# Down products of the preceding group placed ahead of the picking of an odd group's rows

## The chip, the cores and the metric

The kernel runs on one core of one Trainium2 chip. The metric is the device time of one execution in microseconds (us): the median of three runs before the change was 1136.89 us, between 1133.93 and 1136.96 us. In what follows PE is TensorE, DVE is VectorE, ACT is ScalarE, POOL is GpSimd, and SP is SyncE, whose queue here issues the weight loads.

## What is computed

The reference is one layer of a hybrid trunk over 384 tokens (128 context, 256 latent) of width 1024: a Mamba-2 group and an RWKV-7 group in parallel, and then a hierarchical mixture of experts. Only that last part matters here. All is float32.

```python
# t: (384, 1024); 32 experts in 4 groups, two chosen per token; D_EXPERT = 256
gates = jnp.sum(jax.nn.one_hot(expert_id, N_EXPERTS, dtype=jnp.float32) * top_w[..., None], axis=1)
hid = jax.nn.silu(jnp.einsum('td,edf->tef', t, w_gate)) * jnp.einsum('td,edf->tef', t, w_up)
out = jnp.einsum('tef,efd->td', hid * gates[..., None].astype(hid.dtype), w_down)
```

## The kernel before

Each expert gets a chunk of 64 rows, and two experts form a group of 128 rows; the 32 experts make NG = 16 groups, n = 0 to 15. Tokens that an expert gets beyond 64 go into overflow groups, from number 16 on, which a loop of its own handles behind the others; on these inputs it ran once. A group needs 3 MB of weights for each of its two experts: gate and up (4 MB in all for the group) and down (2 MB). Weights are held twice, for even groups (b = 0) and odd groups (b = 1), and not more.

The work of one group n on the engines:

- Its rows, channel-major, come into PSUM banks 0 and 1 in one of two ways. For odd groups, and for overflow groups, `rows_T` (L1239) picks them by 24 f32 matmuls (x48 in the trace) of the tokens with a 0/1 matrix `pick`. For even groups from 2 on, `gathered_T` (L1250) transposes rows that POOL gathered by an indirect DMA (8 products). Group 0 is picked too. DVE's `rows_copy` (L1302, copy at L1306) takes them to SBUF, which releases `gate_up`.
- `gate_up` (L1258, products at L1265): 16 matmuls of 64 columns against 512 (the trace shows each f32 matmul as two, so x32), two experts side by side in the array, in PSUM bank 2 + b. ACT takes the silu (L1324), DVE multiplies (`hidden_mul`, L1312).
- `hidden_T` (L1269, products at L1274): two transposes into bank 4; DVE's `hidden_copy` (L1314, copy at L1318) takes them to SBUF.
- `down_proj` (L1277, products at L1285): 8 matmuls (x16 in the trace) into banks 5 and 6. It waits for `hidden_copy` of its group, for `expert_out` of the group before, and for its down weights. DVE's `expert_out` (L1332, L1336) weighs the result; POOL stores it by an indirect DMA (`scatter_rows`, L1347).

`select` (L1289, L1295 and L1299) makes the next matrix `pick` on DVE. The matrix has one buffer, so a selection waits behind the `rows_copy` that shows that the last picking is done, and each picking waits by `sel_ok` for its own selection.

The order on PE is written out by hand in `pe_group` (L2015). For a group n it is: gate/up of n, hidden transposes of n - 1, rows of n + 1 (picked where n is even, transposed where n is odd), down products of n - 1. Groups 0 to 14 go through `pe_group`, groups 2 to 13 in a loop of six rounds. Behind group 14's turn stand, by hand: picking for overflow group 16, hidden transposes of 14, gate/up of 15, down of 14, hidden transposes and down of 15, and then the overflow loop.

The order on DVE for a group n (L2796): `hidden_copy` of n - 1, `hidden_mul` of n, the gates of n - 1 (L1330), `rows_copy` of n + 1, `select` where n is even, `expert_out` of n - 1.

The order on SP (L1500): for n = 2 to 15, the gate/up weights of n + 1 (issued once gate/up n - 1 is through), then the down weights of n (issued once down n - 2 is through); then in the overflow loop gate/up and down weights of group 16. POOL stores the rows of each group in turn, and ahead of each even one of the first twelve gathers rows for the group four later.

Of the kernel before, what the change touches and what calls it, by code (L numbers as in the profile page):

```python
# [106 lines left out]
def program(nc, a, out):  # L107
    ctx = ExitStack()
    with ctx:
# [3 lines left out]
        def sem(name):  # L113
            return ctx.enter_context(nc.semaphore(name))
# [305 lines left out]
        def block_of(p):  # L420
            return (R, p) if p < 3 else (R + 1 + (p - 3) // 4, (p - 3) % 4)
# [715 lines left out]
        GU_LOADS, DN_LOADS = (4, 8), 2  # L1137
# [39 lines left out]
        dn_in = [sem("down_loaded_0"), sem("down_loaded_1")]  # L1177
# [40 lines left out]
        def late(n, at_least):  # L1218
            return not isinstance(n, int) or n >= at_least
# [19 lines left out]
        def rows_T(pe, n, chosen=None):  # L1239

            pe.wait_ge(sel_ok, n + 1 if chosen is None else chosen)
            if late(n, 1):
                pe.wait_ge(xt_rd, n)
            for k in range(KT):
                for j in range(NTILE):
                    mm = pe.matmul(ps[:, k // 4, P * (k % 4):P * (k % 4) + P], h2[:, j, P * k:P * k + P], pick[:, j, :],  # L1246
                                   start=(j == 0), stop=(j == NTILE - 1))
            mm.then_inc(xt_ps, 1)

        def gathered_T(pe, n, landed):  # L1250

            pe.wait_ge(xg_in, landed)
            pe.wait_ge(xt_rd, n)
            for k in range(KT):
                mm = pe.transpose(ps[:, k // 4, P * (k % 4):P * (k % 4) + P], xg[:, P * k:P * k + P], ident[:, :])
            mm.then_inc(xt_ps, 1)

        def gate_up(pe, n, b, before=2):  # L1258
            pe.wait_ge(xt_rd, n + 1)
            if late(n, 2):  # L1260
                pe.wait_ge(hid_ok, n - (before - 1))
            for k in range(KT):
                for x in range(2):
                    h = slice(CH * x, CH * x + CH)
                    mm = pe.matmul(ps[h, 2 + b, :], xgT[:, b, k, h], gate_up_tile(b, x, k), start=(k == 0),  # L1265
                                   stop=(k == KT - 1), tile_position=(0, CH * x), skip_group_check=True)
            mm.then_inc(gu_ps, 1)

        def hidden_T(pe, m, b):  # L1269
            pe.wait_ge(hid_ok, m + 1)  # L1270
            if late(m, 1):
                pe.wait_ge(ht_rd, m)
            for k in range(2):
                mm = pe.transpose(ps[:, 4, P * k:P * k + P], hid[:, b, P * k:P * k + P], ident[:, :])  # L1274
            mm.then_inc(ht_ps, 1)

        def down_proj(pe, m, b, taken=None):  # L1277
            pe.wait_ge(ht_rd, m + 1)
            if late(m, 1):
                pe.wait_ge(yg_ok, m if taken is None else taken)  # L1280
            for c in range(2):
                for k in range(2):
                    for x in range(2):
                        h = slice(CH * x, CH * x + CH)
                        mm = pe.matmul(ps[h, 5 + c, :], hidT[:, b, k, h], wdn[b][x][:, k, BLK * c:BLK * c + BLK],  # L1285
                                       start=(k == 0), stop=(k == 1), tile_position=(0, CH * x), skip_group_check=True)
            mm.then_inc(dn_ps, 1)
# [365 lines left out]
        def _(pe):  # L1653
# [122 lines left out]
            for i in range(6):  # L1776
                n, j = Z_N[i // 3], i % 3
# [122 lines left out]
            for t in range(RT):  # L1900
                n, col = block_of(t)
# [50 lines left out]
            for k, j in steps:  # L1952
# [6 lines left out]
                for c in range(2):  # L1959
                    first = 0 if j else 5 + c  # L1960
# [54 lines left out]
            def pe_group(i, b, first=False):  # L2015
                n = i * 2 + b
                pe.wait_ge(gu_in[b], i * (16 * GU_LOADS[b]) + 16 * GU_LOADS[b])
                gate_up(pe, n, b)
                if not first:
                    hidden_T(pe, n - 1, 1 - b)  # L2020
                if b == 0:
                    rows_T(pe, n + 1, i + 2)
                else:
                    gathered_T(pe, n + 1, i * 16 + 16)
                if not first:
                    pe.wait_ge(dn_in[1 - b], i * (16 * DN_LOADS) + 16 * DN_LOADS * b)
                    down_proj(pe, n - 1, 1 - b)

            rows_T(pe, 0)
            for b in range(2):  # L2030
                pe_group(0, b, first=(b == 0))
            with pe.Fori(1, NG // 2 - 1) as i:
                for b in range(2):
                    pe_group(i, b)
            pe_group(NG // 2 - 1, 0)
            n = NG - 1
            rows_T(pe, NG, NG // 2 + 2)
# [842 lines left out]
```

## Time and profile before

| | |
|---|---|
| median of three runs | 1136.89 us (1133.93 to 1136.96) |
| the profiled execution | 1122.73 us, of which the span of instructions is 1120.8 us |
| PE busy | 1045.0 us (93%) |
| DVE busy | 590.1 us (53%) |
| ACT busy | 341.6 us (30%) |
| POOL busy | 156.0 us (14%) |
| granted TensorE clock, mean | 0.975 |
| bytes moved by DMA | 207.37 MB, 185 GB/s over the span |

Times of the trace count from the span's first instruction. The span is 1.9 us shorter than the execution's own time. Shares of the whole span are means over stages that differ: the stage of the experts runs from about 829 us to the end, and in it the DMA engines move more than twice their mean rate. "Releaser" is what ended an engine's idle time; the number ahead of it is how long it was idle.

### The profile page before, as it was taken

What the parts mean: (1) busy time and instruction counts of PE and PEld (TensorE: products, weight loads), DVE (VectorE), ACT (ScalarE), POOL (GpSimd) and SP (SyncE); (2) the same over time, 40 slices, a digit from 0 to 9 for tenths busy, and PEclk for the clock granted to TensorE, in tenths of its full rate; (3) what the DMA queues carried; (4) which work ended last, traced back from release to release, by engine and by line L of the source; (5) the groups of instructions that cost most, each with busy time, mean ns of one, the idle gap of its engine ahead of it and who ended that gap; (6) DMA issues with size and microseconds to landing.
All of it is one profiled execution on the core that took longest, in us unless ns stands there. A gap on an engine that the chain in (4) does not pass through costs nothing.

```text
span 1120.8 us, 33483 instructions
## 1 busy us (share of the span) xinstructions
PE 1045.0 (93%) x14964; PEld 643.3 (57%) x14964; DVE 590.1 (53%) x1306; ACT 341.6 (30%) x798; POOL 156.0 (14%) x212
## 2 busy tenths in 40 slices
PE   5999999999998999999999999979999989899895
PEld 4555447666665666676767666665674434444443
DVE  3354005678856666575667666533673333323346
ACT  4222112544443445444545445332330000000002
POOL 7000000122031213030302303000021111101010
PEclk9999999999998999989999998989999989989999
DMA  9955558664111202111120211134399999999883
GB/s 346 354 191 193 202 182 263 185 172 128 28 52 37 79 25 72 41 48 51 39 70 29 70 29 32 32 116 119 156 402 367 416 414 413 412 415 412 331 328 146
DMA packets 87262, 207.37 MB, mean 185 GB/s; under 512 B 15177, under 2 KB 26996, under 8 KB 82519
## 3 DMA queue, kind: packets, MB, share of 16 engines
q1 hardware_dynamic: 78788, 190.08, 46.0%
q10 hardware_dynamic: 4787, 11.13, 3.3%
q0 software_dynamic: 3552, 4.13, 1.0%
q8 instruction: 112, 1.84, 0.7%
q14 instruction: 23, 0.19, 0.0%
HBM read 196.95 MB, written 16.48 MB: 190 GB/s over the span
## 4 chain that ended last, share of the span: by engine, by line
PE 78%; DMA 11%; DVE 4%; issue 3%; ACT 1%; SPq 1%; POOL 0%; ACTq 0%; DVEq 0%; POOLq 0%; PEldq 0%
PE ps L1709 17%; DMA ring_a<-in_moe_w_up 9%; PE ps L1265 7%; PE ps L568 6%; PE ps L632 6%; PE ps L1782 4%; PE ps L1962 3%; PE ps L550 2%; PE ps L1285 2%; PE ps L1668 2%; PE ps L1863 2%; PE ps L482 2%; PE ps L600 2%; PE ps L1246 1%; PE ps L558 1%
## 5 line engine op out<-in xcount | busy, mean ns | idle before, releaser
L1709 PE MATMUL ps<-hT,ring_a 128*128 128x384 f32 x624 | 209.3, 489 | 2.8 <-DVE hT L2406 1.8
L1709 PEld LDWEIGHTS ps<-hT,ring_a 128*128 128x128 f32 x624 | 115.9, 190 | 82.4 <-issue 7.2
L1324 ACT ACTIVATE um_a<-ps 128x256 f32<-128x256 f32 x17 | 6.5, 385 | 264.3 <-PE ps L1265 264.3
L1265 PE MATMUL ps<-ring_a,um_a 128*64 128x512 f32 x288 | 71.0, 650 | 15.2 <-DMA ring_a<-in_moe_w_up 13.7
L2498 DVE SCALAR_TENSOR_TENSOR um_a<-ps,mum,um_a 128x252 f32<-128x252 f32 (+1 forms) x162 | 57.3, 409 | 50.7 <-ACT um_a L2169 49.6
L568 PEld LDWEIGHTS ps<-ring_a 32*32 32x32 f32 x6144 | 62.4, 106 | 36.7 <-issue 23.6
L568 PE MATMUL ps<-ring_a 32*32 32x32 f32 x6144 | 70.8, 195 | 7.4 <-issue 7.3
L1318 DVE COPY um_a<-ps 128x256 f32<-128x256 f32 x17 | 7.2, 424 | 112.0 <-PE ps L1274 112.0
L1246 PE MATMUL ps<-scratch,misc 128*128 128x128 f32 x528 | 61.0, 276 | 1.5 <-DVE misc L2833 1.5
L1246 PEld LDWEIGHTS ps<-scratch,misc 128*128 128x128 f32 x528 | 59.8, 192 | 3.9 <-issue 3.1
L1265 PEld LDWEIGHTS ps<-ring_a,um_a 128*64 128x64 f32 x288 | 22.4, 150 | 62.7 <-issue 58.3
L1265 PE MATMUL ps<-misc,um_a 128*64 128x512 f32 x128 | 56.5, 593 | 1.9 <-DVE um_a L1306 1.4
L632 PE MATMUL ps<-ring_a,mixm 128*128 128x512 f32 x96 | 54.1, 645 | 0.0
L1571 POOL TENSOR_SCALAR_AFFINE_SELECT mixm<-mixm 128x512 f32<-128x512 f32 x24 | 17.7, 763 | 231.9 <-DMA mixm<-decay_sum_rows 231.9
L2169 ACT ACTIVATE um_a<-ps,mum 128x384 f32<-128x384 f32 x27 | 15.7, 581 | 102.5 <-PE ps L1709 102.5
L1013 DVE COPY_PREDICATED ring_a<-lvl,ps 128x128 f32<-128x128 int32 x96 | 26.6, 277 | 35.2 <-PE ps L568 35.2
L1349 POOL DMA_INDIRECT expert_rows<-um_a,tab x16 | 16.4, 1022 | 180.6 <-DVE um_a L1336 180.6
L985 DVE TENSOR_TENSOR ring_a<-ps,tri 128x512 f32<-128x512 f32 x48 | 30.6, 679 | 15.8 <-PE ps L550 15.8
L831 ACT ACTIVATE ring_a<-ps 128x128 f32<-128x128 f32 x96 | 26.4, 277 | 40.1 <-PE ps L568 38.6
L1306 DVE COPY um_a<-ps 128x1024 f32<-128x1024 f32 x17 | 20.8, 1225 | 29.6 <-issue 25.5
L1587 POOL TENSOR_SCALAR misc<-misc,pv,kam 128x768 f32<-128x768 f32 x8 | 7.9, 984 | 195.1 <-ACT misc L791 195.1
L1285 PE MATMUL ps<-ring_a,um_a 128*64 128x512 f32 x144 | 32.8, 598 | 0.7 <-DVE um_a L1318 0.7
(466 smaller groups left out, 1993.6 us busy)
## 6 DMA issues: line engine op xcount, KB each, us to landing
ring_a<-in_w_ada SPq DMA_DIRECT2D x9, 2048.0 KB, 10.8
ring_a<-in_w_in SPq DMA_DIRECT2D x9, 2048.0 KB, 8.5
ring_a<-in_moe_w_gate SPq DMA_DIRECT2D x18, 1024.0 KB, 12.4
ring_a<-in_moe_w_up SPq DMA_DIRECT2D x18, 1024.0 KB, 14.5
ring_a<-in_moe_w_down SPq DMA_DIRECT2D x18, 1024.0 KB, 15.7
ring_a<-in_w_out SPq DMA_DIRECT2D x59, 256.0 KB, 2.7
misc<-in_moe_w_gate SPq DMA_DIRECT2D x16, 512.0 KB
misc<-in_moe_w_up SPq DMA_DIRECT2D x16, 512.0 KB
```

What stands on the lines that cost most here:

```text
L568: mm = pe.matmul(ps[r, 2 * s + 1, m:m + 32], lhs[r, h, d, :], rhs[r, h, d, :], start=True, stop=True, tile_position=(32 * q, 32 * q), skip ...
L632: pe.matmul(ps[:, 7, :], src, mamba_w[n % RING], start=(k == 0), stop=(k == last)).then_inc(half_ps, 1)
L831: act.activation(yc[s].rearrange("p h d c -> p (h d c)"), ps[:, 2 * s + 1, 0:P], ACT.Copy).then_inc(yl_ok, 1)
L985: ins = dve.tensor_tensor(gk[p][:, h].rearrange("p d a t -> p (d a t)"), src, tri[:, :, :].rearrange("p i t -> p (i t)"), ALU.mult)
L1013: dve.copy_predicated(xc[s], level_mask(l, False), ps[:, 2 * s + 1, P:2 * P].rearrange("p (h d q) -> p h d q", h=2, d=2)).then_inc(x_ok, 1)
L1246: mm = pe.matmul(ps[:, k // 4, P * (k % 4):P * (k % 4) + P], h2[:, j, P * k:P * k + P], pick[:, j, :], start=(j == 0), stop=(j == NTILE - 1))
L1265: mm = pe.matmul(ps[h, 2 + b, :], xgT[:, b, k, h], gate_up_tile(b, x, k), start=(k == 0), stop=(k == KT - 1), tile_position=(0, CH * x), s ...
L1285: mm = pe.matmul(ps[h, 5 + c, :], hidT[:, b, k, h], wdn[b][x][:, k, BLK * c:BLK * c + BLK], start=(k == 0), stop=(k == 1), tile_position=( ...
L1709: mm = pe.matmul(ps[:, t % 4 if isinstance(t, int) else t, 0:T], slot(n)[:, k, P * c:P * c + P], hT[:, k, :], start=(k == 0), stop=(k == K ...
L1782: mm = pe.matmul(ps[:, i % 4, :], hT[:, k, P * j:P * j + P], slot(n)[:, k, :], start=(k == 0), stop=(k == KT - 1))
L1962: mm = pe.matmul(ps[:, 2 * j + c, :], um_a[:, k, P * j:P * j + P], wout_tile(k)[:, BLK * c:BLK * c + BLK], start=(k == first), stop=(k == ...
L2498: ins = dve.scalar_tensor_tensor(dst, src, mum[:, m, t:t + 1], dst, ALU.mult, ALU.add)
```

## The change

Inside `pe_group`, for even groups that are not the first, the wait for the preceding group's down weights and its down products move ahead of the picking of the next group's rows. For odd groups the order stays as it was, written with constants in place of `1 - b`. Waited-for values are the same.

```diff
                 if not first:
                     hidden_T(pe, n - 1, 1 - b)
                 if b == 0:
+                    if not first:
+                        pe.wait_ge(dn_in[1], i * (16 * DN_LOADS))
+                        down_proj(pe, n - 1, 1)
                     rows_T(pe, n + 1, i + 2)
                 else:
                     gathered_T(pe, n + 1, i * 16 + 16)
-                if not first:
-                    pe.wait_ge(dn_in[1 - b], i * (16 * DN_LOADS) + 16 * DN_LOADS * b)
-                    down_proj(pe, n - 1, 1 - b)
+                    pe.wait_ge(dn_in[0], i * (16 * DN_LOADS) + 16 * DN_LOADS)
+                    down_proj(pe, n - 1, 0)
```

## Rows read from the trace of the kernel before

**Rows 1.** Busy time by stretch: length, engines, granted clock, DMA share, GB/s.

```profile
core 0: us, PE busy (x) PEld busy (x) DVE busy (x) ACT busy (x) POOL busy (x), PEclk, DMA share, GB/s
836.00:850.00 14.00, 12.59 (x83) 8.08 (x80) 5.34 (x20) 0.39 (x1) 2.11 (x3) 1.00 0.98 389
...
852.00:1056.00 204.00, 189.88 (x1013) 89.03 (x1014) 67.80 (x108) 5.00 (x13) 19.82 (x19) 0.96 1.02 411
1056.00:1064.00 8.00, 8.00 (x56) 5.36 (x55) 3.86 (x10) 0.00 (x0) 0.00 (x0) 1.00 0.41 165
```

**Rows 2.** The chain that ended last, in the expert stage: start us, us, what.

```profile
893.49 22.24 DMA ring_a<-in_moe_w_up
...
916.00 10.01 PE ps L1265 x32
...
927.36 20.14 DMA ring_a<-in_moe_w_up
...
1045.26 8.51 PE ps L1265 x32
1053.76 0.37 PE ps L1274 x2
1054.13 5.36 PE ps L1246 x48
1059.49 3.58 PE ps L1285 x16
1063.08 5.55 PE ps L1246 x48
...
1068.85 7.02 PE ps L1265 x32
```

**Rows 3.** Timeline of PE, gate/up 6, 8, 9, 10, 14: start, us, [idle before].

```profile
916.00 9.98 PE L1265 MATMUL ps<-ring_a,um_a 128*64 128x512 f32 x32 [3.56 <-DMA ring_a<-in_moe_w_up]
...
947.72 7.09 PE L1265 MATMUL ps<-ring_a,um_a 128*64 128x512 f32 x32 [0.73 <-DMA ring_a<-in_moe_w_up]
...
964.34 0.61 PE L1265 MATMUL ps<-misc,um_a 128*64 128x512 f32 x1 [0.22 <-DMA misc<-in_moe_w_up]
...
980.63 10.09 PE L1265 MATMUL ps<-ring_a,um_a 128*64 128x512 f32 x32 [4.38 <-DMA ring_a<-in_moe_w_up]
...
1045.26 8.51 PE L1265 MATMUL ps<-ring_a,um_a 128*64 128x512 f32 x32 [3.58 <-DMA ring_a<-in_moe_w_up]
```

**Rows 4.** Busy time by stretch, behind the waits of gate/up 6 and 14.

```profile
916.00:922.00 6.00, 6.00 (x16) 1.77 (x18) 0.00 (x0) 0.00 (x0) 0.00 (x0) 0.51 1.03 409
...
1044.70:1048.20 3.50, 2.94 (x8) 1.00 (x10) 0.00 (x0) 0.00 (x0) 0.00 (x0) 0.51 1.03 410
```

**Rows 5.** Timeline of group 14's turn on PE and DVE.

```profile
1053.97 5.52 PE L1246 MATMUL ps<-scratch,misc 128*128 128x128 f32 x48
...
1059.58 1.23 DVE L1306 COPY um_a<-ps 128x1024 f32<-128x1024 f32 x1 [3.46 <-issue]
...
1061.64 0.88 DVE L1299 SCALAR_TENSOR_TENSOR scratch<-scratch 128x128 f32<-128x128 f32 x3
...
1063.12 1.23 DVE L1336 TENSOR_TENSOR um_a<-ps,pair 128x1024 f32<-128x1024 f32 x1 [0.61 <-PE ps L1285]
```

**Rows 6.** Timeline of PE, behind group 0's copy and in the overflow group.

```profile
843.52 0.61 PE L1265 MATMUL ps<-misc,um_a 128*64 128x512 f32 x1 [1.41 <-DVE um_a L1306]
...
1094.02 1.51 PE L1285 MATMUL ps<-ring_a,um_a 128*64 128x512 f32 x6 [0.70 <-DVE um_a L1318]
```

**Rows 7.** Down loads L1236 of groups 11 and 13: issue times; issue to landing.

```profile
L1236 SPq DMA_DIRECT2D um_a<-in_moe_w_down x1: 471/471/471, 1000.5 to 1000.5; - x1
...
DMA to landing us min/median/max: 11.3/14.8/18.4
...
L1236 SPq DMA_DIRECT2D um_a<-in_moe_w_down x1: 472/472/472, 1030.0 to 1030.0; - x1
...
DMA to landing us min/median/max: 13.2/17.1/21.0
```

## The prediction

> **What bounds the kernel now.** Only the expert stage at the end is touched, so I first cut the span into stretches [rows 1]. From 852 to 1056 us the DMA engines are busy all the time (share 1.02, 411 GB/s), while TensorE is busy for 189.88 of 204 us. Between 1056 and 1064 us the DMA share falls to 0.41 with TensorE busy for 8.00 of 8.00 us. So there are two regimes: a loop in which weights arrive at a fixed rate, and a tail from about 1054 us in which TensorE is the bound.
>
> Next the chain that ended last [rows 2]. In the loop it goes from the load of one even group's gate/up weights to that group's products, to the next even group's load; neither a down product nor a picking of rows is on it. At 1045.26 us it turns to TensorE: gate/up of group 14 (8.51 us), hidden transposes 0.37, picking for group 15 (5.36), down of group 13 (3.58), picking for overflow group 16 (5.55), gate/up 15 (7.02), down 14, and so on to the end. Everything in the tail stands end to end, with no wait inside the three pieces that the change permutes.
>
> Third, where TensorE waits in the loop [rows 3]: for weights, at the even groups, up to 4.38 us. Gate/up 6, 10 and 14 came after waits of 3.56, 4.38 and 3.58 us and took 9.98, 10.09 and 8.51 us; gate/up 8 after 0.73 us took 7.09 us. The granted clock tells why [rows 4]: 0.51 in 916 to 922 us and again in 1044.7 to 1048.2 us. The engine sat idle before it fell, and the lower of its two levels (1.2 of 2.4 GHz) cost 2.9, 3.0 and 1.4 us.
>
> **The change part by part.** Nothing is added or removed: the same instructions, waits and DMAs. In each even group from 2 to 14 (seven of them; group 0 has no predecessor) the 8 down products (x16 in the trace) of the group before move ahead of the 24 products (x48) that pick the next group's rows. Two covers go.
>
> First, the down products need hidden_copy of VectorE, which starts after the hidden transposes. Before, the picking (5.52 us) stood over it [rows 5]. In the overflow loop the same pair stands bare, and TensorE waits 0.70 us [rows 6]. Cost: 0.7 us per even group.
>
> Second, the next gate/up needs rows_copy, 1.23 us on VectorE after the last picking product. Before, the down products stood over it: the copy starts at 1059.58 and they run from 1059.4 to 1063.1 us [rows 5]. In group 0, which has nothing between, TensorE waits 1.41 us [rows 6]. Cost: 1.4 us in groups 2 to 12.
>
> Together 0.7 + 1.4 = 2.1 us per even group; over groups 2 to 12, 6 x 2.1 = 12.6 us of TensorE time. **This is covered by the waits for weights.** Groups 2 and 4 put gate/up 6 back by 4.2 us against a wait of 3.56 us: it starts 0.7 us later, without the idle time, so at the full clock, 7.1 instead of 9.98 us, and ends 2.2 us earlier than now. Gate/up 8: 2.2 earlier plus 2.1 is even, its 0.73 us wait remains. Gate/up 10: delayed by 2.1, less the 0.2 that gate/up 9 waits, against 4.38. Gate/up 12: its predecessor ends up to 3.0 us earlier (clock), so it too is met. Gate/up 14: 2.1 against 3.58, 1.5 us of waiting left. If the cover were gone, the whole 12.6 us would be paid.
>
> Do the weights come at the same times? SP's queue issues in the same order; what moves is when its waits end. Down weights of odd groups wait for the moved products, so they are issued up to 4.7 us earlier (5.4 - 0.7). Gate/up loads of even groups wait for even gate/up products, up to 3 us earlier by the clock; those of odd groups for odd gate/up products, up to 2.1 us later or less. With loads taking 18 to 22 us from issue to landing [rows 2, 7] at 411 GB/s [rows 1], some 7 MB stand in the queue, and a shift of 2 us cannot empty it. So 0, bounded by the largest shifts, -3 and +2.1 us. The moved products also need their own weights sooner: group 13's second half landed at 1030.0 + 21.0 = 1051.0 us, group 11's at 1000.5 + 18.4 = 1018.9 us [rows 7]; they would be wanted at about 1053 and 1021 us. Met, with 2 us to spare: 0, and 0 to 1 us if DMA is slower.
>
> On VectorE, expert_out of the odd group's rows (0.61 us of waiting now, [rows 5]) queues behind rows_copy and select, so its rows are stored by POOL about 4 us later (picking 5.4 us + copy and selection 3.0, less the 0.6 that it waits now, and with the down's 3.6 taken off). The next down products and the next row gather come over 7 us later: nobody waits. SP, POOL and ACT get no instruction more.
>
> **The tail (group 14).** Here there are no weights to wait for. Group 14's picking is followed by another picking, for group 16, and that needs not only rows_copy but select: from 1059.58 (copy) to the end of the third L1299 at 1061.64 + 0.88 = 1062.52 us, 2.94 us [rows 5]. Before, the down of group 13 covered this with 0.5 us to spare. Now it is bare: 2.94 plus the step there and back of 0.2 us, rounded to 3.2 us; bounds 2.9 and 3.5. With the 0.7 us before the down, the tail grows by 3.9 us.
>
> Against that, gate/up 14 after a short wait only: 8.5 down to 7.1 us, -1.4 us; bounds 0 (clock still falls) and -1.4.
>
> And the new hole of 3.2 us on TensorE in front of the second picking is of the size that let the clock fall: the clock was at 0.51 behind waits of 3.56 and 3.58 us [rows 3, 4] and 1.00 over the stretch that holds the wait of 1.41 us [rows 1, 6]. No row has 3.2 us; it is nearest to 3.56 us. Price from rows 3: 1.4 to 3.0 us, 0 if it stays up; I take 2.2, the middle. The Trainium skill (TensorE: Matmul & The Clock Gate, HAM oscillation) says that idle gaps between groups of matmuls put the array back to its halved clock each time; here rows 3 and 4 agree for the long waits, and by that rule alone this hole costs, while an ungated clock would make it free.
>
> The sum: 0.7 + 3.2 - 1.4 + 2.2 = +4.7 us on the path. The profiled execution took 1122.73 us (span 1120.8 us), so 1127.4 us for a like one. The timed runs lie higher, median 1136.89 (1133.93 to 1136.96); I put the same difference on the median: 1136.89 + 4.7 = **1141.6 us**. If those runs are longer because weights come slower, waits at gate/up 14 are longer, the 1.4 us isn't given back, and it is nearer +6.
>
> **The rivals.**
> *As forecast* (chance 0.55): DMA absorbs the loop, the tail pays: from +3.5 to +6.9 us (3.9 + 3.0, nothing given back).
> *The clock stays up in the hole* (0.18): 3.9 - 1.4 = +2.5 us, 1139.4. For it: 3.2 us is shorter than any wait after which it fell.
> *The loop is a chain of latencies, not of bandwidth* (0.12), the case on the other side. The chain reads as a load issued at 893.49 us, gate/up at 916.00, the next load issued at 927.36 [rows 2]. If a load's landing follows from its issue, the 2.9 + 3.0 + 1.4 = 7.3 us that gate/up 6, 10 and 14 give back come off the end, while the new stalls lie beside the chain: 3.9 - 7.3 = -3.4 us, 1133.5, or -1.2 us with the clock's fall in the tail. It decides as soon as the DMA queues run empty before the load is issued; the share of 1.02 speaks against it.
> *Nothing covers the loop* (0.08): 12.6 + 3.9 = +16.5 us, 1153.4. The Trainium skill (Perfetto Trace Analysis, Matmuls) asks that the evacuation of one group of products overlap the next group's; the change gives up just that overlap. Rows 5 and 6 agree on the price, but the waits of rows 3 leave it room.
> *No difference* (0.07): the tail's end is set by something later than TensorE, such as the overflow group's weights, which would be issued some 5 us sooner: 1136.9. The chain shows no such wait.
>
> **How the numbers follow.** A measurement of this kernel tells about 0.3%, 3.4 us, from no change. Slower by more: nearly all of the forecast (0.51) and the exposed loop (0.08), 0.59. Faster: half of the latency chain with its noise, 0.07. Within: 0.34. The range leaves out the exposed loop and half of the latency chain: from 1134.5 (-2.4) to 1145.5 us (+6.9 and some scatter of the runs).
>
> **What the profile of the changed kernel would show.** Waits of TensorE for hidden_copy, 0.7 us x7, and for rows_copy, 1.4 us x6, where now there are none; shorter waits for weights at gate/up 6, 10 and 14, and 7.1 us instead of 8.5 to 10 for them; landing of the last even gate/up load within a microsecond of now, measured from the stage's start; one hole of 3 us ahead of the last picking of the loop, with the granted clock at 0.5 behind it; the DMA hole from 1056 us shorter. The prediction is wrong if the waits for weights keep their length, if the weights land earlier, or if the tail's products find another cover.

## The result, and the profile after

Twenty runs of each kernel give a median of 1138.91 us after (1131.53 to 1144.53) and 1133.7 us before (1128.91 to 1137.18). The ratio is 1.0044, with a 95% interval from 1.0026 to 1.0061: slower by 5.0 us, between 3.0 and 6.9 us. Forecast were +4.7 us and 1141.6 us; the time lies in the range, and the sign is the one forecast. The 2.7 us between 1138.91 and 1141.6 come from the base: over twenty runs the kernel before has a median 3.2 us below that of the three runs on which the forecast was put.

The profiled execution took 1142.25 us after and 1122.73 us before. That difference of 19.5 us must not be laid on the change. The stage of the experts begins, for this purpose, where SP issues its first weights. From SP's timeline of the kernel after (start, us, engine, line, what):

```profile
814.92 0.35 SPq L1475 DMA_DIRECT2D mixm<-in_final_norm_w  x1
...
1072.45 0.37 SPq L1236 DMA_DIRECT2D hT<-in_moe_w_down  x1
...
1076.76 0.37 SPq L1228 DMA_DIRECT2D ring_a<-in_moe_w_gate  x1
```

And of the kernel before:

```profile
800.18 0.35 SPq L1475 DMA_DIRECT2D mixm<-in_final_norm_w  x1
...
1063.12 0.37 SPq L1236 DMA_DIRECT2D hT<-in_moe_w_down  x1
...
1067.09 0.37 SPq L1228 DMA_DIRECT2D ring_a<-in_moe_w_gate  x1
```

Of the 19.5 us, 14.7 arise ahead of the stage, in code that is the same in both; single executions of one kernel lie some 0.5% to either side of its median. Counted from the first row of each, the stage took 320.67 us before and 325.53 us after, **+4.86 us**, which agrees with the timed runs. All comparisons below count from the stage's start.

| from the stage's start, us | before | after | difference |
|---|---|---|---|
| gate/up 14 begins | 245.08 | 245.88 | +0.80 |
| gate/up 14 to gate/up 15 | 23.52 | 27.58 | +4.06 |
| gate/up 15 to gate/up 16 | 15.98 | 15.98 | 0 |
| gate/up 16 to the end | 36.09 | 36.09 | 0 |

So in this execution groups 0 to 13 took 0.80 us more than before, and group 14's turn 4.06 us more. How little the loop lost is seen in PE's waits, by what ended them, from 855 to 1100 us of the kernel after (us in total, times, longest us):

```profile
PE ps L1265 <- DVE um_a L1306: 9.6, 7, 1.4
PE ps L1265 <- DMA ring_a<-in_moe_w_up: 5.5, 3, 2.8
PE ps L1285 <- issue: 3.9, 7, 0.6
PE ps L1246 <- DVE scratch L1299: 3.1, 1, 3.1
```

The same view of the kernel before had none for the two copies in the loop, and for the weights:

```profile
PE ps L1265 <- DMA ring_a<-in_moe_w_up: 13.7, 5, 4.4
```

Both copies stand bare now: `rows_copy` 1.4 us a time (one of the seven is group 0's, which [rows 6] had already), `hidden_copy` 0.56 us a time, seven times. The waits for weights shrank by 8.2 us. What is left of them, and group 14's turn, in PE's timeline of the kernel after (answers to [rows 3, 5]):

```profile
995.45 7.09 PE L1265 MATMUL ps<-ring_a,um_a 128*64 128x512 f32 x32 [1.76 <-DMA ring_a<-in_moe_w_up]
...
1028.75 1.08 PE L1265 MATMUL ps<-ring_a,um_a 128*64 128x512 f32 x4 [2.79 <-DMA ring_a<-in_moe_w_up]
...
1049.05 0.64 PE L1265 MATMUL ps<-misc,um_a 128*64 128x512 f32 x1 [1.37 <-DVE um_a L1306]
...
1060.80 7.04 PE L1265 MATMUL ps<-ring_a,um_a 128*64 128x512 f32 x32
...
1068.76 0.61 PE L1285 MATMUL ps<-hT,um_a 128*64 128x512 f32 x1 [0.56 <-issue]
...
1072.35 5.62 PE L1246 MATMUL ps<-scratch,misc 128*128 128x128 f32 x48
...
1081.05 7.18 PE L1246 MATMUL ps<-scratch,misc 128*128 128x128 f32 x48 [3.08 <-DVE scratch L1299]
```

These are gate/up 10, 12, 13 and 14, the down of 13 and the two pickings. Gate/up 14 has no wait and takes 7.04 us, where it took 8.51 behind 3.58 us. Between the two pickings, which before had the down of 13 between them, TensorE is idle for 3.08 us. The chain that ended last of the kernel after (start, us, what) goes through VectorE at that place, where that of before stayed on TensorE [rows 2]:

```profile
1028.75 8.78 PE ps L1265 x32
...
1060.96 6.87 PE ps L1265 x32
1067.83 0.37 PE ps L1274 x2
1068.20 0.56 issue
...
1078.07 1.23 DVE um_a L1306
...
1079.40 0.69 DVE scratch L1295 x3
...
1080.39 0.62 DVE scratch L1299 x2
1081.01 0.04 issue
1081.05 7.18 PE ps L1246 x48
```

The granted clock around the hole, from the busy times by stretch of the kernel after (length, engines, clock, DMA share, GB/s; answers to [rows 1, 4]):

```profile
1070.70:1078.70 8.00, 7.27 (x57) 5.78 (x52) 0.63 (x1) 0.00 (x0) 0.00 (x0) 1.00 1.00 379
1077.90:1080.90 3.00, 0.07 (x1) 0.00 (x0) 2.76 (x8) 0.00 (x0) 0.00 (x0) 1.00 1.05 360
1081.00:1084.30 3.30, 3.25 (x15) 3.25 (x16) 1.13 (x1) 0.00 (x0) 0.96 (x1) 0.50 1.02 421
1084.40:1088.00 3.60, 3.60 (x35) 3.60 (x34) 0.00 (x0) 0.00 (x0) 0.00 (x0) 1.00 1.02 426
```

The clock is at its upper level in the hole (idle), falls to 0.50 for the 3.3 us behind it (15 products where the next 3.6 us hold 35), and is back. The first row is the stretch that answers to 1056 to 1064 us of before: DMA share 1.00 where it was 0.41. The down weights of 15 are issued 5.4 us earlier, counted from the stage's start.

The 4.06 us, piece by piece, from start to start: gate/up 14 -1.47; idle ahead of the down +0.56; the hole +3.08; the first picking occupies 5.62 instead of 5.36 us, as its last products have nothing behind them that overlaps, +0.26; the second picking up to gate/up 15 is 7.33 instead of 5.70 us, +1.63 (1.56 of it is what the picking itself takes longer than at the full clock, 7.18 against 5.62).

### The profile page after: what moved, and what is told of

It is laid out like the page before. It is cut to its first block, busy times and chain, and to the rows that moved or that the text cites. A ratio compares the mean times of both kernels' runs of the same rounds, so it can differ in the third digit from the quotient of the medians.

```text
span 1140.5 us, 33483 instructions
## 1 busy us (share of the span) xinstructions
PE 1054.2 (92%) x14964; PEld 651.4 (57%) x14964; DVE 590.3 (52%) x1306; ACT 342.5 (30%) x798; POOL 156.4 (14%) x212
## 4 chain that ended last, share of the span: by engine, by line
PE 79%; DMA 7%; issue 7%; DVE 5%; ACT 1%; SPq 1%; POOL 0%; ACTq 0%; DVEq 0%; POOLq 0%; PEldq 0%
PE ps L1709 17%; PE ps L1265 8%; PE ps L568 6%; DMA ring_a<-in_moe_w_up 6%; PE ps L632 6%; PE ps L1782 4%; PE ps L1962 3%; PE ps L550 2%; PE ps L1285 2%; PE ps L1668 2%; PE ps L1863 2%; PE ps L482 2%; PE ps L600 2%; PE ps L708 1%; PE ps L558 1%
## 5 line engine op out<-in xcount | busy, mean ns | idle before, releaser
L1265 PE MATMUL ps<-ring_a,um_a 128*64 128x512 f32 x288 | 65.3, 607 | 7.0 <-DMA ring_a<-in_moe_w_up 5.5
L1246 PE MATMUL ps<-scratch,misc 128*128 128x128 f32 x528 | 63.3, 281 | 4.6 <-DVE scratch L1299 3.1
L985 DVE TENSOR_TENSOR ring_a<-ps,tri 128x512 f32<-128x512 f32 x48 | 30.6, 679 | 16.6 <-PE ps L550 16.5
L1285 PE MATMUL ps<-hT,um_a 128*64 128x512 f32 x64 | 28.9, 595 | 5.3 <-issue 3.9
```

Source lines behind the costliest of these rows:

```text
L985: ins = dve.tensor_tensor(gk[p][:, h].rearrange("p d a t -> p (d a t)"), src, tri[:, :, :].rearrange("p i t -> p (i t)"), ALU.mult)
```

## The experiments

Each edit is made in the kernel named. Where products of the identity matrix are added (`keep_warm`, each shown twice in the trace), they write PSUM bank 7, which nobody reads there. Where a ratio is given, it is against the kernel before on the same chip, with its 95% interval; 0.001 is 1.1 us. "14 to 15" is the time from the start of gate/up 14 to that of gate/up 15.

**The two halves apart.** e1_loop_only has the new order in groups 2 to 12 and the old one in group 14, where `i` is a plain integer:

```diff
                 if b == 0:
-                    if not first:
+                    if not first and not isinstance(i, int):
                         pe.wait_ge(dn_in[1], i * (16 * DN_LOADS))
                         down_proj(pe, n - 1, 1)
                     rows_T(pe, n + 1, i + 2)
+                    if not first and not (not isinstance(i, int)):
+                        pe.wait_ge(dn_in[1], i * (16 * DN_LOADS))
+                        down_proj(pe, n - 1, 1)
```

> The new order in groups 2 to 12 only; group 14, the last even one, keeps the old order. Against the kernel before. Theory (weights cover the loop, the tail pays): the 12.6 us of new waits disappear in the waits for weights, so between -1.4 and +1 us, 0 as the likeliest; in the trace no hole of 3 us ahead of the picking for group 16. Rival (nothing covers the loop, the tail is free): +4 to +5 us, as the whole change. Rival (chain of latencies in the loop): -5 to -7 us, because gate/up 6 and 10 run at the full clock.

e2_last_only is the same edit with the two conditions exchanged: the old order in the loop, the new one in group 14 alone.

> The new order in group 14 only; groups 2 to 12 keep the old one. Theory: the tail pays 0.7 us ahead of the down and 3.1 us ahead of the picking for group 16, and 1.5 to 3 us for the clock that falls in that hole: +5 to +7 us, 5.5 the likeliest, nothing given back at gate/up 14. Rival (the loop pays): 0 to +1 us.

Measured: the loop alone 0.9978 [0.9947, 1.0009], which is -2.5 us (-6.0 to +1.0), and group 14 alone 1.0034 [1.001, 1.0059], which is +3.8 us (+1.1 to +6.7), less than the +5 to +7 expected of it. Together they make +1.4 us where the whole change has +5.0; with these intervals that is no contradiction. PE's timeline of e1_loop_only at gate/up 14, and then that of e2_last_only at gate/up 14 and the second picking:

```profile
1056.24 7.09 PE L1265 MATMUL ps<-ring_a,um_a 128*64 128x512 f32 x32 [1.48 <-DMA ring_a<-in_moe_w_up]
```

```profile
1058.25 7.09 PE L1265 MATMUL ps<-ring_a,um_a 128*64 128x512 f32 x32 [3.57 <-DMA ring_a<-in_moe_w_up]
...
1078.55 5.62 PE L1246 MATMUL ps<-scratch,misc 128*128 128x128 f32 x48 [3.07 <-DVE scratch L1299]
```

In e1_loop_only 14 to 15 took 22.11 us, 1.41 less than before, and gate/up 14 began 0.65 us later than before if both count from gate/up 0 (ahead of that, this execution had lost 3.3 us to a fall of the clock in the router's part, outside the change). The wait of 1.48 us at gate/up 14 is the 1.5 us of the prediction. The execution gave its gain back at the end: its down of 16 took 5.27 us instead of 3.7 behind a fall of the clock, and its silu of 16 came 1.3 us late, of which more below. So the loop's six turns show no loss, and the loss is in group 14. In e2_last_only 14 to 15 took 26.07 us: the hole is there, but the clock stayed up both behind the wait of 3.57 us and behind the hole. The lengths of idle time are those after which it fell in the kernels before (3.58) and after (3.08). Gate/up 14 began at 247.30 us from the stage's start, 2.2 us later than in the kernel before, although the loop is the same in both: so much do two executions differ there.

**The hole filled.** e3_after_warm is the kernel after with 13 products of the identity in the hole:

```diff
             n = NG - 1
+            keep_warm(pe, ps[:, 7, 0:P], 13)
             rows_T(pe, NG, NG // 2 + 2)
```

> The changed kernel with 13 products of the identity (2.9 us, PSUM bank 7, read by nobody) in the hole ahead of the picking for group 16. They leave the hole's length and keep TensorE active in it. Theory: the 48 records of that picking take 5.6 us instead of 7.18, so 1.5 us less than the changed kernel, +3 to +4 us against the kernel before. Rival (the clock is no part of it): the same as the changed kernel, +5.

Measured: 1.0016 [0.9993, 1.004]. PE's timeline of e3_after_warm:

```profile
1061.89 3.07 PE L467 MATMUL ps<-ident 128*128 128x128 f32 x26
...
1065.13 5.62 PE L1246 MATMUL ps<-scratch,misc 128*128 128x128 f32 x48 [0.17 <-DVE scratch L1299]
```

The picking starts no earlier, but takes 5.62 instead of 7.18 us; 14 to 15 is 26.02 us, 1.56 less than after, and the stage 323.96 us, 1.57 less. Everything else stood still, so the clock's fall costs just these 1.6 us where it happens, and the wait for the selection is the other 3. That the filling kept the clock up isn't shown by one execution, as in e2_last_only it stayed up in the empty hole too. The timed runs, +1.8 us (-0.8 to +4.5) against the +3 to +4 expected and the +5.0 of the change, point the same way and don't settle it.

**The second picking put elsewhere.** e4_after_pick_late is the kernel after with the picking for group 16 moved behind gate/up 15, so that `select` has that time:

```diff
-            rows_T(pe, NG, NG // 2 + 2)
             hidden_T(pe, n - 1, 0)
             pe.wait_ge(gu_in[1], NG // 2 * 16 * GU_LOADS[1])
             gate_up(pe, n, 1)
+            rows_T(pe, NG, NG // 2 + 2)
```

> The changed kernel with the picking for group 16 moved behind gate/up 15, so that gate/up 15 and not the picking follows the picking for group 15. Theory (the hole of 3.1 us comes from the selection in front of that second picking, and the clock's fall from the hole): the hole shrinks to about 1.0 us, what rows_copy leaves behind the hidden transposes, the picking takes 5.5 us at the full clock; 2.1 us and up to 1.5 us less than the changed kernel: +1 to +2 us against the kernel before. Rival (the tail is bound by something else, such as the down product's 0.7 us or DMA): the same as the changed kernel, +5.

Measured: 1.001 [0.9978, 1.0042]. PE's timeline of e4_after_pick_late:

```profile
1063.45 5.62 PE L1246 MATMUL ps<-scratch,misc 128*128 128x128 f32 x48
1068.91 0.38 PE L1274 MATMUL ps<-ident,um_a 128*128 128x128 f32 x2
1070.49 0.61 PE L1265 MATMUL ps<-misc,um_a 128*64 128x512 f32 x1 [1.20 <-issue]
```

The 3.08 us are gone; what is late next is `rows_copy`, for which gate/up 15 waits 1.20 us. Gate/up 14 to 16 takes 40.28 us, against 43.56 after and 39.50 before, and the stage 323.34 us, 2.2 less than after (gate/up 14 began 1.1 us later in it). The timed +1.1 us (-2.5 to +4.7) lies in the expected +1 to +2. So it is the selection, and not the copy alone, that made group 14 dear, as the prediction had it.

**The cover, without the new order.** e5_before_delay is the kernel before, with ten products of the identity (2.2 us) behind the picking of groups 2 to 12. It costs TensorE about as much in each even group as the new order does, and moves nothing.

```diff
                 if b == 0:
                     rows_T(pe, n + 1, i + 2)
+                    if not first and not isinstance(i, int):
+                        keep_warm(pe, ps[:, 7, 0:P], 10)
```

> The kernel before, its order untouched, with 10 products of the identity (2.2 us) behind the picking in groups 2 to 12: the same time on TensorE as the change's waits in the loop, without its reordering. Theory (TensorE has that room in the loop, whatever it is spent on): -1.4 to +1 us against the kernel before; the waits for weights shrink by about 12 us in all, counting the slower products. Rival (the room comes from down weights asked for earlier, which this kernel doesn't do): +3 us or more.

Measured: 1.0012 [0.9991, 1.0033]. PE's waits of e5_before_delay, and then its ACT's timeline at the end:

```profile
PE ps L1265 <- DMA ring_a<-in_moe_w_up: 6.1, 3, 3.1
```

```profile
1097.31 0.37 ACTq L2352 DMA_DIRECT2D um_a<-expert_rows  x1
...
1099.76 0.38 ACT L1324 ACTIVATE um_a<-ps 128x256 f32<-128x256 f32 x1 [17.18 <-issue]
```

13.2 us of added work (6 x 2.2) moved the start of gate/up 14 from 245.08 to 245.49 us only, and the waits for weights from 13.7 to 6.1 us, by 7.6 and not by the expected 12. The timed +1.4 us (-1.0 to +3.7) doesn't tell the expected -1.4 to +1 from the rival's +3 or more; the start of gate/up 14 does. 14 to 15 took 22.06 us, as gate/up 14 again ran in 7.04 us. But of these 1.46 us nearly all was given back at the end: from gate/up 16 on it took 37.57 instead of 36.09 us. The two rows of ACT tell where. The silu of group 16 starts 1.6 us after its gate/up is through (at 1098.14 us), since ACT first waits for the stored rows of group 15 and then issues the loads of `expert_rows`. In the kernel before, ACT's timeline has

```profile
1089.54 0.37 ACTq L2350 DMA_DIRECT2D um_a<-expert_rows  x1
...
1091.99 0.38 ACT L1324 ACTIVATE um_a<-ps 128x256 f32<-128x256 f32 x1 [15.69 <-PE ps L1265]
```

with gate/up 16 through at 1091.85 us, so nothing was late.

**More delay on top of the change.** e6_after_delay puts the same ten products behind the picking of the kernel after; e9_after_delay_long puts 24 (5.3 us).

```diff
                     rows_T(pe, n + 1, i + 2)
+                    if not first and not isinstance(i, int):
+                        keep_warm(pe, ps[:, 7, 0:P], 10)
```

> The changed kernel with 10 products of the identity (2.2 us) more behind the picking in groups 2 to 12: a second dose of what the change put there. Theory: the changed kernel's TensorE still waits 5.5 us for weights in the loop and loses 1.7 us to the clock, so of 13.2 us more some 6 us stick out at the end: +10 to +13 us against the kernel before, and no wait for weights left except of less than 1 us. Rival (chain of latencies in the loop, the even groups' chain does not pass through this spot): the same as the changed kernel, +5.

> The changed kernel with 24 products of the identity (5.3 us) behind the picking in groups 2 to 12. The filler stands first in the 1.4 us hole of rows_copy, so it adds 3.9 us a group to TensorE's chain: from 30.3 to 34.2 us for two groups, against some 32.3 us in which their weights arrive. Theory (TensorE has room up to the rate of the weights, and no further): gate/up 14 starts at 56.3 + 6 x 34.2 = 261.5 us from the stage's start instead of 245.9, so +15 to +16 us on the changed kernel, +20 us against the kernel before, and no wait for weights left in the loop. Rival (chain of latencies that passes the even groups' gate/up and their loads only): the same as the changed kernel, +5.

Measured: e6_after_delay 1.0022 [0.9995, 1.0049], and e9_after_delay_long 1.0183 [1.0133, 1.0234], from four runs of it. The expectation for e6_after_delay, +10 to +13 us, was wrong (measured +2.5), because the products stand where TensorE waits for `rows_copy`, and fill those 1.4 us before they cost anything. Net they are 0.8 us in each even group. Rows of e6_after_delay, PE's waits:

```profile
PE ps L1265 <- DMA ring_a<-in_moe_w_up: 2.6, 2, 1.8
```

and its timeline:

```profile
1074.52 8.56 PE L1246 MATMUL ps<-scratch,misc 128*128 128x128 f32 x48 [3.07 <-DVE scratch L1299]
```

Gate/up 14 began at 246.12 us, so the 4.8 us were still covered. In e9_after_delay_long the same reckoning gave 261.5 us for it, and it came at 261.75 us, with no wait for weights left: once TensorE needs longer for two groups (34.2 us) than their weights do (32.6 us, the mean distance at which the even groups' loads landed before, from 81.79 to 245.03 us in five steps), each microsecond more is paid. The timed +20.6 us is the +20 expected. The same holes stand in both: 3.07 us, with pickings of 8.56 and 7.25 us behind them.

**The gain at gate/up 14 taken alone.** e7_before_warm14 is the kernel before, with 15 products of the identity (3.3 us by the estimate, 3.61 in the trace) in its wait for gate/up 14's weights:

```diff
+            keep_warm(pe, ps[:, 7, 0:P], 15)
             pe_group(NG // 2 - 1, 0)
```

> The kernel before with 15 products of the identity (3.3 us) in front of gate/up 14, inside its wait for weights. Theory: gate/up 14 takes 7.1 us instead of 8.5 us where the clock fell in that wait; -1.4 to 0 us against the kernel before, so not to be told from it by the timed runs; the stretch from the start of gate/up 14 to that of gate/up 15 is 22.1 us. Rival (gate/up 14 isn't on the path): the stretch is the same, but the start of gate/up 14 comes later by what it saves.

Measured: 0.9963 [0.9929, 0.9996], a median of 1128.32 against 1130.71 us. PE's timeline of e7_before_warm14:

```profile
1049.26 3.61 PE L467 MATMUL ps<-ident 128*128 128x128 f32 x30
1052.92 7.09 PE L1265 MATMUL ps<-ring_a,um_a 128*64 128x512 f32 x32
```

Gate/up 14 takes 7.09 us and 14 to 15 takes 22.10, so this term of the prediction has its size without the new order. (Here too one execution doesn't show what kept the clock up: in e2_last_only it stayed up behind the empty wait.) From gate/up 16 on, 36.67 us: 0.6 us are given back by ACT, as in e5_before_delay. The timed -4.2 us (-8.0 to -0.5) is more than the whole term of 1.4 us can give, its interval ends just short of 1, and e10_warm14_rows_by_sp below, with the same filling, measured +2.3 us; a gain isn't shown.

**Both gains together.** e8_loop_pick_in_wait is e1_loop_only with the picking for 16 moved behind the hidden transposes of 15, where the overflow part of e1_loop_only waits for a copy anyway:

```diff
-            rows_T(pe, NG, NG // 2 + 2)
             hidden_T(pe, n - 1, 0)
...
             hidden_T(pe, NG - 1, 1)
+            rows_T(pe, NG, NG // 2 + 2)
             pe.wait_ge(dn_in[1], NG // 2 * (16 * DN_LOADS))
```

> New order in groups 2 to 12, old order in group 14, and the picking for group 16 moved behind the hidden transposes of 15, into the wait of 1.4 us that TensorE has there in every run. Theory (the tail is bound by TensorE): 1.4 to 1.8 us less than with the new order in groups 2 to 12 alone, -2 to -4 us against the kernel before. Rival (VectorE's chain to gate/up 16 takes over): no gain or a loss, as rows_copy for group 16 then comes later than the down products need it.

Measured: 0.9989 [0.9957, 1.0021]. DVE's copy of 16's rows and PE's gate/up 16, from the timelines of e8_loop_pick_in_wait:

```profile
1086.41 1.22 DVE L1306 COPY um_a<-ps 128x1024 f32<-128x1024 f32 x1 [3.02 <-PE ps L1246]
...
1091.23 2.35 PE L1265 MATMUL ps<-ring_a,um_a 128*64 128x512 f32 x9 [1.38 <-DMA ring_a<-in_moe_w_up]
```

Gate/up 14 to 16 took 37.91 us against 38.09 in e1_loop_only. One wait of 1.4 us was filled and another of 1.38 us opened in front of gate/up 16. The gain failed to come, as the rival had it, but not by its cause: VectorE's copy was through at 1087.63 us, and what ended the wait were the weights of group 16, the last of them issued at 1075.21 us and landed 15.8 us later. From gate/up 16 to the end it took 38.59 us, 2.5 more than before, with the silu 0.8 us late and the down of 16 at 5.35 instead of 3.65 us.

**ACT's late silu.** e10_warm14_rows_by_sp is e7_before_warm14, and e11_loop_rows_by_sp is e1_loop_only, each with the waits for the stored rows and the three loads behind them moved from ACT's queue to SP's:

```diff
# SP, behind its overflow loop
+            sp.wait_ge(gu_ps, NG)
+            for b in range(2):
+                sp.wait_ge(yst[b], NG // 2 * 16)
+            for j in range(NTILE):
+                sp.dma_start(cmb[j], y_dram.rearrange("(k j p) c -> j p k c", k=2, j=NTILE)[j]).then_inc(comb[j], 16)
# ACT
             act.wait_ge(gu_ps, NG)
-            for b in range(2):
-                act.wait_ge(yst[b], NG // 2 * 16)
-            for j in range(NTILE):
-                act.dma_start(cmb[j], y_dram.rearrange("(k j p) c -> j p k c", k=2, j=NTILE)[j]).then_inc(comb[j], 16)
```

> The kernel with the 3.3 us of identity products in front of gate/up 14, and the waits for the stored rows with the three loads of expert rows moved from ACT's queue to SP's. In its profile without that move the silu of group 16 came 0.8 us after gate/up 16, behind those waits on ACT. Theory (the tail's gain is held back by ACT's queue, which waits for the rows of group 15 to be stored): silu follows gate/up 16 within 0.1 us, 0.8 to 1.6 us less than without the move. Rival (the stored rows themselves end the stage): the same time, the wait moves behind the overflow loop to the loads of rows.

> New order in groups 2 to 12 alone, and the loads of expert rows on SP's queue as well. Theory: the stretch from the start of gate/up 16 to the end is 36.1 us or less instead of 37 to 39 us; -2 to -4 us against the kernel before. Rival (as for the other kernel of this pair): no better than with the new order in groups 2 to 12 alone, -2.5.

Measured: 1.002 [0.9987, 1.0052] and 0.9996 [0.9968, 1.0024]. In the chain of e10_warm14_rows_by_sp the silu follows at once:

```profile
1088.46 7.11 PE ps L1265 x32
1095.57 0.02 issue
1095.59 0.04 ACTq L1323
1095.63 0.04 issue
1095.67 0.39 ACT um_a L1324
```

From gate/up 16 to the end it took 36.25 and 36.08 us, and the stage 319.96 and 320.33 us, 0.7 and 0.3 less than before. So the reading of ACT's queue is right: the silu comes at once. What it is worth doesn't show in the timed runs: e10_warm14_rows_by_sp lies 6.5 us above e7_before_warm14 where 0.8 to 1.6 less were expected, and e11_loop_rows_by_sp has -0.5 us (-3.6 to +2.7) where -2 to -4 were. No version is shown to beat the kernel before.

## Why the prediction was right, step by step

- **The regimes** [rows 1, 2]: right. The loop is held by weights and the tail by TensorE; e1_loop_only and e2_last_only put the loss into group 14, and in e5_before_delay 2.2 us more in each even group moved gate/up 14 by 0.4 us. That no down product or picking is on the loop's chain holds only from the load issued at 893.49 us on: ahead of it, from 852 to 891 us, the chain of the kernel before runs along TensorE, downs and pickings included.
- **Bare `hidden_copy`, 0.7 us; bare `rows_copy`, 1.4 us** [rows 5, 6]: 0.56 and 1.37 us, seven and six times as said. The row for the first came from the overflow group, where it was 0.70.
- **Covered by waits for weights** [rows 3]: right in sum, with one step wrong. Gate/up 6 came 1.0 us later, without a wait and at 7.04 us (forecast: 0.7 later, at 7.1). Gate/up 10 waited 1.76 us and ran in 7.09. But gate/up 12 "is met" failed: its load came 0.9 us later than before and TensorE 0.5 us earlier, so its wait grew from 1.41 to 2.79 us, the clock fell, and it took 8.78 us. That fall ate 1.7 us of the room ahead of gate/up 14, which was reached at 245.88 us, with nothing of the forecast 1.5 us of waiting left.
- **Landing of weights, "0, bounded by -3 and +2.1"**: nothing measured speaks against 0. The load of gate/up 14 landed at 245.70 instead of 245.03 us, but 0.67 us is within what executions of the loop before the change differ by: with its order of the loop the same load landed 0.6 us later than in the kernel before in e10_warm14_rows_by_sp, 0.7 in e7_before_warm14 and 2.2 in e2_last_only, counted from gate/up 0. Gate/up 14 itself began 0.18 us behind its load, as TensorE arrived last. The +0.80 us of the table, which the sum did not have, is therefore not shown to be a price of the change. The moved products' own weights were met: no L1285 waited for a DMA.
- **The hole, 3.2 us** [rows 5]: 3.08 idle and 0.26 for the picking that nothing overlaps, 3.34.
- **`expert_out` about 4 us later, and nobody waits**: the row below, from DVE's timeline of the kernel after, is 3.05 us later than in [rows 5] once both count from the stage's start, a microsecond less than forecast, and PE waits for it nowhere in the stretch above.

```profile
1080.91 1.22 DVE L1336 TENSOR_TENSOR um_a<-ps,pair 128x1024 f32<-128x1024 f32 x1
```

- **Gate/up 14 at the full clock, -1.4 us**: -1.47; -1.42 in e7_before_warm14, without the new order.
- **The clock behind the hole, 2.2 us of 0 or 1.4 to 3.0**: 1.63, the mis-sized term. The mechanism was right, as the clock of 0.50 behind the hole shows, but it has no fixed price: 0 in e2_last_only, 1.6 in the kernel after and in e9_after_delay_long, 2.9 in e6_after_delay.

With measured values the sum is 0.80 - 1.47 + 0.56 + 3.34 + 1.63 = +4.86 us. Two errors nearly cancel: the clock by -0.6 and the start of gate/up 14 by +0.8, the second of them no more than scatter. That the sum comes within 0.2 us is luck to that extent; that the parts of group 14's turn come out one by one is not. The timed +5.0 us is a mean over executions in which the clock's terms come out differently; its interval from 3.0 to 6.9 us holds the forecast and, narrowly, excludes the rival *the clock stays up in the hole* (+2.5) as the mean case, though e2_last_only shows that it happens in single executions.

The other rivals: *a chain of latencies* forecast -3.4 or -1.2 us. In e5_before_delay gate/up 6 and 10 ran at the full clock and saved 5.9 us, and gate/up 10 ended 3.3 us earlier than before. The load of gate/up 12, whose first issue came those 3.3 us earlier too, still landed 0.7 us later than before. Its landing did not follow from its issue, and the timed interval excludes both numbers too, so it falls. *Nothing covers the loop* (+16.5) falls by the same run; it is what happens in e9_after_delay_long, when the room is spent. *No difference* falls by the interval.

The rule of the Trainium skill (TensorE: Matmul & The Clock Gate, HAM oscillation) that gaps between groups of matmuls put the array back to the halved clock agrees with the kernel after, where the hole cost 1.6 us, and not with e2_last_only, where a hole of 3.07 us cost nothing. That section of the Trainium skill describes waits for DMA. Of the kept traces' waits for weights, the six of 4.36 to 5.26 us agree with it, and the one of 3.57 us in e2_last_only doesn't.

## What to carry to other kernels

A bare copy between two groups of matmuls cost next to nothing here as long as TensorE needed less time for two groups than their weights did to arrive (30.3 against 32.6 us), and was paid in full beyond that (34.2 us, in e9_after_delay_long): read the room from the waits for weights at the loop's own steps. The last turn of such a loop has no weights to wait for, and often another dependence (here a selection behind the copy); cost it by itself, or leave the old order in it. A gain ahead of the end is only kept if every queue behind it can follow. In the four traces with a shortened tail in which ACT still waited for the stored rows (e1_loop_only, e5_before_delay, e7_before_warm14, e8_loop_pick_in_wait) the silu of 16 was late and the stretch behind gate/up 16 took 36.7 to 39.0 us; without those waits on ACT it took 36.3 and 36.1.

## What was not expected of the hardware

**Equal idle time, different clock.** TensorE's idle time ahead of a piece, and what the piece then took (gate/up 7.04 to 7.09 us and picking 5.62 us at the full clock):

| idle, us | piece | took, us | kernel |
|---|---|---|---|
| 2.12 | gate/up 12 | 7.09 | e2_last_only |
| 2.77 | gate/up 12 | 7.09 | e1_loop_only |
| 2.77 | gate/up 12 | 8.78 | e4_after_pick_late |
| 2.79 | gate/up 12 | 8.78 | after |
| 3.07 | picking 16 | 5.62 | e2_last_only |
| 3.08 | picking 16 | 7.18 | after |
| 3.07 | picking 16 | 8.56 | e6_after_delay |
| 3.08 | gate/up 12 | 7.09 | e10_warm14_rows_by_sp |
| 3.57 | gate/up 14 | 7.09 | e2_last_only |
| 3.58 | gate/up 14 | 8.51 | before |
| 4.38 | gate/up 10 | 10.09 | before |

Holes of the same length to 0.02 us cost nothing, 1.6 or 2.9 us. The price differs behind longer waits as well: gate/up 10 behind 4.37 or 4.38 us took 10.09 us (before), 9.40 (e2_last_only) and 8.78 (e10_warm14_rows_by_sp). What decides between them was not tried, and stays open.

**Landings that scatter.** From gate/up 0 to the landing of gate/up 14's load it took 215.7 us in the kernel before, 216.3, 216.4 and 217.9 us in three kernels with the same order in the loop (e10_warm14_rows_by_sp, e7_before_warm14, e2_last_only), and 216.4 us in the kernel after. What makes one execution's loads later than another's was not tried; a difference of 1 us at this place in two single traces says nothing about a change.

**A store of varying length ahead of a queue's work.** The store of group 15's rows on POOL's queue took 2.7 us from issue to landing in the kernels before and after, 3.3 in e7_before_warm14, 4.0 in e1_loop_only and 4.2 us in e5_before_delay; in all of these it was issued 5.1 us ahead of the end of gate/up 16. The 1.5 us more in e5_before_delay are what made ACT's silu late. Why the store took longer there was not tried.
